# Eight gathered rows scaled on ScalarE and added on GpSimd beside the second block's coefficient matrix

**Profiler page.** One profiled execution on the slowest core, in us unless ns is written; L12 is line 12 of the kernel. 1 busy time (PEld: TensorE's weight loads), 2 busy tenths in 40 slices (PEclk: granted clock), 3 DMA queues, 4 the chain that ended last, 5 costly groups with the idle time before them and its releaser, 6 DMA issues.

```text
span 2891.1 us, 30550 instructions
## 1 busy us (share of the span) xinstructions
PE 2627.9 (91%) x11608; PEld 2038.4 (71%) x11608; DVE 2138.4 (74%) x2836; ACT 621.4 (21%) x1328; POOL 911.1 (32%) x712
## 2 busy tenths in 40 slices
PE   7999999999999999999999998776676648999998
PEld 6888778855687787578657687666666635666665
DVE  6797476697896757425677778989999888656666
ACT  1121240300100210121000221221477765000000
POOL 1100001000010100000000036767677676666664
PEclk9999999999999999999999999888877759999999
DMA  9954469888787743325878789999999998999998
GB/s 403 421 223 146 175 241 411 352 305 348 277 336 302 292 145 136 142 102 222 347 274 321 278 352 417 421 421 415 413 421 412 399 352 296 408 415 414 413 414 357
DMA packets 147734, 935.10 MB, mean 323 GB/s; under 512 B 16400, under 2 KB 16656, under 8 KB 53136
## 3 DMA queue, kind: packets, MB, share of 16 engines
q0 software_dynamic: 101376, 604.02, 52.3%
q1 hardware_dynamic: 44784, 320.66, 28.6%
q10 hardware_dynamic: 1440, 8.59, 0.7%
HBM read 929.02 MB, written 4.19 MB: 323 GB/s over the span
## 4 chain that ended last, share of the span: by engine, by line
PE 67%; DVE 11%; DMA 9%; ACT 6%; POOL 4%; issue 3%; DVEq 0%; SPq 0%; POOLq 0%
PE G L652 30%; PE M L1331 14%; PE M L979 6%; DMA aring<-peer_u,proj 3%; PE B L979 3%; ACT vec L1743 2%; DVE aring L2692 2%; POOL ring L624 2%; PE M L1283 2%; PE G L979 2%; POOL aring L624 2%; DMA aring<-ada 1%; PE G L1271 1%; PE M L893 1%; ACT vec L1748 1%
## 5 line engine op out<-in xcount | busy, mean ns | idle before, releaser
L652 PE MATMUL G<-h,ring 128*128 128x256 f32 x2784 | 610.2, 380 | 0.0
L652 PEld LDWEIGHTS G<-h,ring 128*128 128x128 f32 x2784 | 527.4, 190 | 79.3 <-issue 6.7
L609 POOL DMA_DIRECT2D aring<-ada x176 | 93.1, 529 | 1445.5 <-DVE mods L1879 1399.9
L1879 DVE CUSTOM_DVE_ANT_0 aring<-aring,acc,vec 128x2048 f32<-128x2048 f32 x160 | 372.4, 2351 | 57.5 <-DMA aring<-ada 54.5
L652 PE MATMUL G<-proj,ring 128*128 128x256 f32 x1472 | 322.1, 380 | 1.0 <-DVE proj L2515 0.9
L652 PEld LDWEIGHTS G<-proj,ring 128*128 128x128 f32 x1472 | 279.7, 191 | 41.4 <-issue 3.2
L1331 PE MATMUL M<-sq,mix 128*128 128x512 f32 x688 | 301.6, 594 | 1.2 <-DMA sq<-v_blocks 1.2
L624 POOL DMA_INDIRECT aring<-peer_u,proj x131 | 229.9, 1755 | 155.8 <-DVE proj L2645 51.8
L2692 DVE CUSTOM_DVE_ANT_0 aring<-sq,aring 128x2048 f32<-128x2048 f32 x107 | 244.1, 2291 | 36.2 <-DMA aring<-peer_u,proj 35.0
L1331 PEld LDWEIGHTS M<-sq,mix 128*128 128x128 f32 x688 | 203.5, 297 | 91.0 <-DMA sq<-v_blocks 2.0
L2720 DVE SCALAR_TENSOR_TENSOR vec<-acc,dots,vec 128x1024 f32<-128x1024 f32 x147 | 188.9, 1285 | 96.0 <-DMA acc<-v_rows,proj 85.8
(11 more groups left out here) (519 smaller groups left out, 3795.7 us busy)
## 6 DMA issues: line engine op xcount, KB each, us to landing
ring<-weights SPq DMA_DIRECT2D x217, 1024.0 KB, 6.6
aring<-ada POOLq DMA_DIRECT2D x176, 1024.0 KB, 9.2
sq<-v_blocks SPq DMA_DIRECT2D x43, 1024.0 KB
proj<-v_blocks SPq DMA_DIRECT2D x21, 1024.0 KB
ring<-first SPq DMA_DIRECT2D x16, 896.0 KB, 10.0
sq<-ada POOLq DMA_DIRECT2D x8, 1024.0 KB, 20.4
acc<-ada POOLq DMA_DIRECT2D x4, 1024.0 KB, 19.8
proj<-ada POOLq DMA_DIRECT2D x4, 1024.0 KB, 23.9
```

The lines of the kernel that those rows point to most:

```text
L609: pool.dma_start(ada_at(n), ada[n]).then_inc(ada_in[ada_slot(n)], 16)
L652: mm = nc.tensor.matmul(bank[:, 0:TOK], lhsT=ring[:, slot, weights_at + t * P:weights_at + (t + 1) * P], rhs=rhs[:, t, :], start=(t == ord ...
L1879: V_.tensor_tensor_reduce(out=tile, in0=tile, in1=vector, scale=1.0, scalar=bias, op0=ALU.mult, op1=ALU.add, accum_out=column).then_inc(ad ...
```

**Old kernel.**

| what | value |
|---|---|
| time, median of 3 (lowest to highest) | 2889.9 us (2887.84 to 2890.3) |
| the profiled execution's own time, and its span | 2892.87 us, 2891.1 us |
| busy: PE, DVE, ACT, POOL | 91%, 74%, 21%, 32% of the span |
| first add of a gathered row | starts at 2356.41 us |
| gathers that wait for TensorE's row, two periods of four groups | start at 2372.69, 2382.88 and 2393.03 us |
| dense products resume after the burst | 2439.80 us |
| stretch 2400 to 2439 us: PE, DVE, ACT, POOL busy | 31.21, 36.69, 29.27, 29.91 us of 39.00 |
| stretch 2500 to 2600 us: PE, DVE busy, DMA rate | 100.00, 57.70 us of 100.00, 413 GB/s |
| dense products in one piece in the chain of waits | 405.52 us from 2448.00 us |

**Reference program.**

```python
a = jnp.einsum('td,ted->te', xc, expert_u[ic])
a = jax.nn.gelu(a, approximate=False) * wc
return jnp.einsum('te,ted->td', a, expert_v[ic])      # 256 tokens, 128 experts each, 2048 wide
```

**Change tried.** In each four groups of the burst VectorE adds rows in three, and marks only in the fourth. Rows 2, 7, 12, ..., 37 (`V_ON_POOL`) go another way: after copying group 4i + 2 out, ScalarE scales the row in place (the first into `total`), and GpSimd adds it to the second block's half of `total`, right before it issues the gather into that row's slot. Since these are rows of the second block of tokens and the others of the first, `V_ROW` maps the order of the gathers to the row that each fetches; the first block then ends eight places later. After the burst VectorE goes on with row 40, as before.

```diff
 V_ON_PE = [4 + 5 * i for i in range(8)]
+V_ON_POOL = [2 + 5 * i for i in range(8)]
+SECTION_ROWS = 5 * len(V_ON_PE)
+FIRST_BLOCK_ROWS = NSLOT + len(V_ON_POOL)
...
+V_ROW = []
+for _n in range(2 * NSLOT):
+    _first = _n - sum(_m < _n for _m in V_ON_POOL)
+    V_ROW.append(NSLOT + V_ON_POOL.index(_n) if _n in V_ON_POOL else (_first if _first < NSLOT else _n))
...
+            def add_row(i):
+
+                y = total[:, HALF:D]
+                pool.wait_ge(v_pooled, 16 + i - 1)
+                pool.wait_ge(v_scaled, 16 + i + 1)
+                nc.gpsimd.tensor_tensor(y, y, v_slots[V_SLOT[V_ON_POOL[i]]], ALU.add).then_inc(v_pooled, 1)
...
                 if V_BEFORE[n] in V_ON_PE:
                     pool.wait_ge(v_summed, V_ON_PE.index(V_BEFORE[n]) + 1)
+                elif V_BEFORE[n] in V_ON_POOL:
+                    i = V_ON_POOL.index(V_BEFORE[n])
+                    if i > 0:
+                        add_row(i)
+                        pool.wait_ge(v_pooled, 16 + i)
+                    else:
+                        pool.wait_ge(v_scaled, 16 + 1)
                 elif V_BEFORE[n] is not None:
                     pool.wait_ge(v_added, v_on_dve_before(V_BEFORE[n]) + 1)
-                where = bass.IndirectOffsetOnAxis(picks[:, n:n + 1], 0)
+                where = bass.IndirectOffsetOnAxis(picks[:, V_ROW[n]:V_ROW[n] + 1], 0)
...
+            def scale_row(i):
+
+                n = V_ON_POOL[i]
+                row = v_slots[V_SLOT[n]]
+                act.wait_ge(v_in[V_SLOT[n]], 16 * V_COUNT[n])
+                nc.scalar.activation(row if i else total[:, HALF:D], row, ACT.Copy, scale=dots[:, 1, 1, i:i + 1]).then_inc(v_scaled, 1)
...
                 if g + 1 < P // 4:
                     weigh_hot(g + 1)
                 keep_mix(1, g)
+                if g % 4 == 2:
+                    scale_row(g // 4)
...
-            in_burst = [n for n in range(P // 4 + len(V_ON_PE)) if n not in V_ON_PE]
+            in_burst = [n for n in range(SECTION_ROWS) if n not in V_ON_PE + V_ON_POOL]
             for g in range(P // 4):
                 if g >= len(MARKED_AT):
                     one_hots(g)
-                v_add(in_burst[g])
+                if g % 4 != 3:
+                    v_add(in_burst[g - g // 4])
```

More of the change, by code:

```diff
@@ L256, in v_on_dve_before @@
 def v_on_dve_before(n):
-    return n - sum(m < n for m in V_ON_PE + V_LAST_ON_PE)
+    return n - sum(m < n for m in V_ON_PE + V_ON_POOL + V_LAST_ON_PE)
+V_ROW = []
+for _n in range(2 * NSLOT):
+    _first = _n - sum(_m < _n for _m in V_ON_POOL)
+    V_ROW.append(NSLOT + V_ON_POOL.index(_n) if _n in V_ON_POOL else (_first if _first < NSLOT else _n))
 V_SLOT, V_COUNT, V_BEFORE = [], [], []
@@ L446, in build @@
         x_in = [sem(f"x_in{k}") for k in range(4)]
+        v_scaled, v_pooled = x_in[1:3]
         shift_done, ctx_scaled = sem("shift_done"), sem("ctx_scaled")
@@ L1816, in make_diag @@
                     act.wait_ge(v_summed, i - 1)
-                nc.scalar.activation(diag(i), ident, ACT.Copy, scale=dots[:, 1, n // NSLOT, n % NSLOT:n % NSLOT + 1]).then_inc(diag_made, 1)
+                nc.scalar.activation(diag(i), ident, ACT.Copy, scale=dots[:, 1, 0, V_ROW[n]:V_ROW[n] + 1]).then_inc(diag_made, 1)
+            def scale_row(i):
[3 more added lines that the diff above has]
+                nc.scalar.activation(row if i else total[:, HALF:D], row, ACT.Copy, scale=dots[:, 1, 1, i:i + 1]).then_inc(v_scaled, 1)
             act.wait_ge(turned_kept, 4)
@@ L2710, in v_add @@
             def v_add(n):
-                tk = n // NSLOT
+                tk, s = V_ROW[n] // NSLOT, V_ROW[n] % NSLOT
                 y = total[:, tk * HALF:(tk + 1) * HALF]
-                c = dots[:, 1, tk, n % NSLOT:n % NSLOT + 1]
+                c = dots[:, 1, tk, s:s + 1]
                 dve.wait_ge(v_in[V_SLOT[n]], 16 * V_COUNT[n])
-                if n % NSLOT == 0:
+                if V_ROW[n] == FIRST_BLOCK_ROWS:
+                    dve.wait_ge(v_pooled, 16 + len(V_ON_POOL) - 1)
+                if V_ROW[n] == 0:
                     V_.tensor_scalar(y, v_slots[V_SLOT[n]], c, None, ALU.mult).then_inc(v_added, 1)
@@ L2763, in _ @@
                     one_hots(g)
-                v_add(in_burst[g])
+                if g % 4 != 3:
+                    v_add(in_burst[g - g // 4])
             def finish_gathered(tk):
-                dve.wait_ge(v_added, v_on_dve_before(NSLOT * (tk + 1)))
+                dve.wait_ge(v_added, v_on_dve_before(2 * NSLOT if tk else FIRST_BLOCK_ROWS))
                 y, x_half = total[:, tk * HALF:(tk + 1) * HALF], x_tok[:, tk * D:tk * D + HALF]
@@ L2786, in add_sums_of_rows @@
                     step(tt(y, y, O[half][:, 0:512], ALU.add))
-            for n in range(P // 4 + len(V_ON_PE), 2 * NSLOT):
-                if n == NSLOT + 8:
+            for n in range(SECTION_ROWS, 2 * NSLOT):
+                if n == FIRST_BLOCK_ROWS:
                     dve.wait_ge(v_summed, len(V_ON_PE))
-                    dve.wait_ge(v_added, v_on_dve_before(NSLOT))
+                    dve.wait_ge(v_added, v_on_dve_before(FIRST_BLOCK_ROWS))
                     add_sums_of_rows(0)
```

**Effect.** Run time went up by 1.3%.

| | before | changed |
|---|---|---|
| median (lowest to highest), us | 2890.1 (2887.84 to 2894.27) | 2925.65 (2923.68 to 2932.45) |
| ratio, 95% interval | | 1.0126, 1.0105 to 1.0146 |
| span of the profiled execution, us | 2891.1 | 2921.9 |
| transpose of the second block's coefficients, which opens the burst | 2356.43 | 2353.59 |
| dense products resume | 2439.81 | 2470.01 |

The kernel became 35.6 us slower by the medians. So the whole of it lies in the burst.

The account below looks back on a forecast made before the run. VectorE was taken as nearest to a bound before; the change adds a loop whose links sum to 14.1 us, about 14.3 with hand-overs, against 10.15 us per four groups. 6.5 x 4.15 = 27 us gives 2916 us, range 2899 to 2930.

Parts of the forecast that it names:

- GpSimd's add: In the burst's loop: GpSimd adds row 12 as two adds' worth of 1063 ns for 512 elements, 2.1 us.
- this ring: In the burst: a loop of waits through a slot, about 14.3 us for four groups against 10.15 us, 27 us in all.
- Landing: In the burst's loop: row 13 is gathered and lands 5.2 us after its issue.
- VectorE's add, the marking and the weighting: In the burst's loop: VectorE adds row 13, 1.3 us, marks group 11, 1.2 us; ScalarE weights it, 1.3 us.
- The copy and the scaling: In the burst's loop: ScalarE copies group 10 out, 0.6 us, and only then scales row 12, about 1.15 us.
- The gather behind it: In the burst's loop: GpSimd issues gather 17, 0.94 us and 0.3 us between, before it may start gather 18.
- 6.5 turns: Rows 8 to 38 of the burst: six turns and part of a seventh, each 4.15 us longer, 27 us.
- the dense products and the tail: After the burst: TensorE's dense products and the tail keep their length, so nothing gives the 27 us back.
- strongest other case: In the burst: rows land early, VectorE alone paces, 10.3 us come off, 2879.6 us; faster by over 0.2%: chance 0.07.
- VectorE's 10.0 us of work: In the burst before: VectorE's markings and adds, 10.0 us in four groups of a measured 10.15 us, nearest to a bound.

**Why the prediction was right.**

**The main cause.** The burst is the stretch in which the second block's coefficient matrix is made in 32 groups: VectorE marks one-hot matrices, ScalarE weights them, TensorE multiplies them and ScalarE copies the product out, while gathered rows are added. The change makes the burst 33.0 us longer, 116.4 us instead of 83.4, because it closes a ring of waits through two slots of the buffer for gathered rows: a gathered row must land before VectorE adds it, and only behind that add does VectorE mark the next group, only behind that marking does ScalarE weight it and then scale the row for GpSimd, and only behind GpSimd's add is the next row gathered. One turn, four groups, takes 15.2 us where four groups took 10.15 us. The prediction named this ring and put it at 14.3 us a turn and 27 us in all; it forecast 2916 us, and 2925.65 us was measured, inside 2899 to 2930 us. The chain of waits of the changed kernel has every link of this ring in the forecast order, so the mechanism was right; the size came out low.

**That it is the order, half of it.** With VectorE's third add put behind the next marking, and the same work on every engine, the burst fell from 116.4 to 98.8 us; with the scaling one group earlier it fell to 102.6 us. By the medians, each against the kernel before beside it, it is 18.5 and 17.6 of 35.6 us. An order that costs nothing in instructions was worth about half of the loss. Neither order took the ring away: it then closed once in eight groups, 24.1 and 25.9 us, which is 12.1 and 13.0 us for four.

**The other half is GpSimd's add, and the prediction had it as a link only.** With GpSimd's adds left out and the order kept, one turn fell from 15.2 to 12.5 us and the median, against the kernel before, by 19.9 us; with VectorE's third add moved behind the next marking as well, leaving the adds out gave 11.1 us. In the ring the add counts as its 2.35 us and as the longer gather behind it, 1.63 us instead of 0.94. Outside the ring it counts as well: seven such adds put into the kernel before, where nothing in the burst waits for their result, lengthened its burst by 9.8 us, since VectorE's marking, 1.22 us, takes up to 3.4 us beside one. The prediction put this at nothing. In the changed kernel it costs little, as the markings beside an add aren't links of the turn; it shows once the order is eased, and the two reordered kernels ended at 2910 us and not at 2889 to 2902 us, as the ring alone had it.

**The sizes, term by term.** Landing was put at 5.2 us from issue and took 5.3; VectorE's add, the marking and the weighting were put at 1.3, 1.2 and 1.3 us and took 1.29, 1.15 and 1.28. The copy and the scaling overlap what follows them, 0.48 and 1.05 us instead of 0.6 and 1.15. GpSimd's add was put at twice the 1063 ns of a 512-column one, 2.1 us, and took 2.35. The gather behind it was put at 0.94 us with 0.3 us between, from one row; the gathers into these slots had a mean of 1.4 us in the kernel before (1397 ns from 2345 to 2475 us), and this one took 1.63 us, with 0.26 us ahead of it and 0.31 behind. So the add and the gather were put 1.2 us too low and the copy, the scaling and the marking 0.3 us too high, which is the difference between 14.3 and 15.2 us a turn. Times the prediction's own 6.5 turns the measured 15.22 us give 5.07 x 6.5 = 33.0 us, the growth of the burst, where 27 us were forecast. That this fits to the tenth is luck: the openings of two profiled bursts, from the transpose to VectorE's add of row 3, differed by 4.1 us. The medians differ by 35.6 us and the profiled executions by 30.8, within the spread of the runs.

**Nothing given back.** The prediction said that the dense products and the tail keep their length. From their return to the end of the span it was 451.3 us before and 451.9 us after.

**The gain that was looked for.** Eight adds of 1.286 us were taken from VectorE, 10.3 us. Nothing of it shows: with VectorE's third add moved behind the next marking and GpSimd's adds left out, the burst was 87.7 us, still 4.3 us above the kernel that adds all on VectorE. The prediction's strongest other case, that rows land early enough and VectorE alone sets the pace, needs a burst some 10 us below 83.4, and no run came near. The prediction set VectorE's 10.0 us of work beside a measured 10.15 us and took VectorE for the bound. But the kernel before has a ring of its own, through the row that TensorE adds. This is a period of its chain of waits:

```profile
2372.69 5.27 DMA proj<-v_rows,proj
...
2378.10 1.70 PE B L1322 x2
2379.80 1.71 PE G L1271 x8
2381.51 1.11 PE B L1322 x2
...
2382.88 5.24 DMA proj<-v_rows,proj
```

The row lands 5.27 us after its gather was issued, TensorE adds it in two parts around a group's product, and only then is the next one gathered into its slot: 10.19 us, in which no add of VectorE is a link. From 2356.81 to 2394.85 us the chain runs through such rows; VectorE's adds are links of it only from 2403 us on. So by this chain the adds that were taken out of the first half of the burst could have given nothing back. A kernel with these adds left out and nothing put in their place, which would measure what they are worth, wasn't run.

**VectorE and GpSimd.** The trace has a marking that starts 0.5 us into an add of GpSimd and ends 1.08 us behind it, having taken 2.93 us. The Trainium skill, page "SBUF — State Buffer", section "SBUF: two separate sides", has the pair of ports that the two engines share as "an **exclusive lock**, not a bandwidth split", taken also by a VectorE operation with two SBUF inputs against a GpSimd operation that reads SBUF. By that rule the marking would run only when the add is over, and the trace agrees: 2393.99 us plus about 1.1 us is its end at 2395.07, and the six markings that meet an add in this burst end 1.07 to 1.09 us behind it.

**What to carry to other kernels.**

Before work is handed to an idle engine, write down what its result frees, and follow that once round: here a slot, a gather, a landing, and the engine that was to be relieved. A ring that closes sets the pace by the sum of its links, however idle each engine in it is; the sign in a profile is that every engine's busy share falls together, and that each waits for another's result.

An engine with a third of its time free isn't free for elementwise work beside VectorE if the two exclude each other. Count such an add as time of both engines: here 2.35 us of GpSimd, and up to 2.2 us more of a marking on VectorE (3.38 us instead of 1.22), to save 1.29 us.

A stage whose busiest engine is near its bound may have a ring of the same length beside it. Look in the chain of waits before for the engine that is to be relieved: where it is no link, no gain is to be forecast from relieving it.

**What the runs showed of the hardware.**

A marking on VectorE (two inputs in SBUF, 128x1024 float32) alone took 1.22 us, and 2.3 to 3.4 us beside an add on GpSimd; its mean over the burst went from 1222 to 1599 ns with seven such adds in the kernel before. The add itself had a mean of 2347 ns in the changed kernel and took 3.28 us where a marking had begun 0.16 us ahead of it, at 2388.64 us in the kernel with the scaling one group earlier. So either of the two can lose, the one that begins later. The gather's instruction on GpSimd took 0.94 us or 1.6 to 2.0 us in the same burst. Behind six of the changed kernel's seven adds of GpSimd it was 1.63 us; behind the last, with nothing under way on VectorE, it was 0.94 us, but 0.94 us was also seen with a marking under way (2388.61 us in the kernel before). What makes it long wasn't tried apart.
